# One-hot column keys moved from VectorE to ScalarE, with fewer picked rows done ahead of the build, in a two-block network on one core

## The diff under test

ScalarE makes `hotB` for all four tokens of a quad, VectorE makes only `hotA`. `cols_` is kept negated, so that Abs needs no scale. `BEFORE` goes from 250 to 178, so 72 of the picks move from ahead of the build to behind it.

```diff
-                BEFORE = 250
+                BEFORE = 178
...
-                            act.activation(cols_[:, n * P:(n + 1) * P], bank[0][:, 128:256], ACT.Copy)
+                            act.activation(cols_[:, n * P:(n + 1) * P], bank[0][:, 128:256], ACT.Copy, scale=-1.0)
...
                         def weighted_keys(q):
                             if q >= 2:
                                 act.wait_ge(g_ps, q - 1)
-                            for u in range(2):
+                            for u in range(4):
                                 t = 4 * q + u
-                                act.activation(hotB[:, q % 2, u, :], cc("iota"), ACT.Abs, bias=cols_[:, t:t + 1],
-                                               scale=-1.0).then_inc(a_far, 1)
-                            for u in range(2):
+                                act.activation(hotB[:, q % 2, u, :], cc("iota"), ACT.Abs, bias=cols_[:, t:t + 1]).then_inc(a_far, 1)
+                            for u in range(4):
                                 t = 4 * q + u
-                                act.wait_ge(a_far, 2 * q + u + 1)
+                                act.wait_ge(a_far, t + 1)
                                 w = act.activation(hotB[:, q % 2, u, :], hotB[:, q % 2, u, :], ACT.Relu, bias=wts[:, t:t + 1],
                                                    scale=neg[:, t:t + 1])
                             w.then_inc(a_col, 1)
...
                             r = slice(4 * q, 4 * q + 4)
                             dve.tensor_tensor(hotA[:, q % 2, :, :], cc("iota").unsqueeze(1).to_broadcast([P, 4, P]),
-                                              rows_[:, r].unsqueeze(2).to_broadcast([P, 4, P]), ALU.is_equal)
-                            for u in (2, 3):
-                                t = 4 * q + u
-                                ins = dve.tensor_scalar(hotB[:, q % 2, u, :], cc("iota"), cols_[:, t:t + 1], wts[:, t:t + 1],
-                                                        ALU.is_equal, ALU.mult)
-                            ins.then_inc(v_hot, 1)
+                                              rows_[:, r].unsqueeze(2).to_broadcast([P, 4, P]), ALU.is_equal).then_inc(v_hot, 1)
```

## What the kernel has to compute

```python
def one(t):                                    # 128 tokens
    q = (t @ wq).reshape(TOKEN_BLOCK, PEER_HEADS, 2, PEER_DK // 2)
    s = jnp.einsum("thpd,hpnd->thpn", q, sub_keys)
    st, it = lax.top_k(s, 16)
    ...                                        # 16 best of 16 x 16 sums, for each of 8 heads
    e = jnp.take_along_axis(cidx, pos, axis=-1)      # row * 128 + column, 128 picks a token
    g = jax.nn.softmax(best, axis=-1)
    u = jnp.take(eu, e, axis=0)                # 16384 experts of 1024
    act = gelu(jnp.einsum("thkd,td->thk", u, t))
    return jnp.einsum("thk,thkd->td", g * act, jnp.take(ev, e, axis=0))
```

## Baseline

| | before |
|---|---|
| median of 3 runs | 3425.08 us (3419.05 to 3431.23) |
| profiled execution, own time | 3425.08 us |
| its span in the profile | 3423.2 us |
| TensorE busy | 3111.7 us (91%) |
| VectorE busy | 2355.1 us (69%) |
| ScalarE busy | 1121.3 us (33%) |
| GpSimd busy | 1057.5 us (31%) |
| picks, `u`: L2491 | 256 of mean 1246 ns |
| picks, `v`: L2497 | 254 recorded, of mean 1286 ns |
| `down`: L2354 | 1024 matmuls, 442.1 us |

### One profiled run, no edit

One profiled execution on the slowest core, in us unless ns is written; L12 is line 12 of the kernel. 1 busy time (PEld: TensorE's weight loads), 2 busy tenths in 40 slices (PEclk: granted clock), 3 DMA queues, 4 the chain that ended last, 5 costly groups with the idle time before them and its releaser, 6 DMA issues. The chain is left out here.

```text
span 3423.2 us, 48390 instructions
## 1 busy us (share of the span) xinstructions
PE 3111.7 (91%) x17340; PEld 2550.8 (75%) x17340; DVE 2355.1 (69%) x4543; ACT 1121.3 (33%) x2140; POOL 1057.5 (31%) x712
## 2 busy tenths in 40 slices
PE   9999999999989999388067999998989999999998
PEld 8788889987778888377056444445878999998887
DVE  7554647668745999755699655555774988975555
ACT  5344424543422111011045100002544444444554
POOL 4556118300000344645643545443004930000000
PEclk9999999999989999789555899998989999999999
DMA  7666855531123899899866899995314544445554
GB/s 272 226 235 233 297 188 194 168 131 65 50 81 135 305 338 330 305 349 386 272 193 181 319 388 389 385 380 206 107 47 149 180 158 148 147 156 194 192 194 139
DMA packets 211819, 754.16 MB, mean 220 GB/s; under 512 B 23456, under 2 KB 29216, under 8 KB 211616
## 3 DMA queue, kind: packets, MB, share of 16 engines
q1 hardware_dynamic: 135184, 480.59, 40.1%
q0 software_dynamic: 73728, 268.47, 22.1%
q10 hardware_dynamic: 2704, 2.38, 0.2%
HBM read 748.20 MB, written 1.05 MB: 219 GB/s over the span
## 5 line engine op out<-in xcount | busy, mean ns | idle before, releaser
L2292 POOL DMA_INDIRECT ring_hi<-in_u_rows,arena x256 | 293.2, 1145 | 748.7 <-DVE arena L2583 385.2
L275 PE MATMUL bank<-H,ring 128*128 128x256 f32 x2304 | 500.9, 380 | 5.5 <-ACT arena L2434 2.8
L275 PEld LDWEIGHTS bank<-H,ring 128*128 128x128 f32 x2304 | 438.7, 191 | 66.7 <-ACT arena L2434 3.2
L2497 DVE SCALAR_TENSOR_TENSOR H<-ring_hi,arena,H 128x1024 f32<-128x1024 f32 x254 | 326.6, 1286 | 222.7 <-DMA ring_hi<-in_v_rows,arena 219.5
L2354 PE MATMUL bank<-ring,arena 128*128 128x512 f32 x1024 | 442.1, 595 | 1.4 <-DVE arena L2602 1.4
L290 POOL TENSOR_TENSOR ring_r<-ring,ring_hi_r 128x1024 fp32r<-128x1024 f32 x133 | 321.2, 2417 | 362.5 <-ACT ring_hi_r L284 362.4
L2491 DVE CUSTOM_DVE_ANT_1 ring_hi<-ring_hi,H 128x1024 f32<-128x1024 f32 x256 | 318.0, 1246 | 101.8 <-DMA ring_hi<-in_u_rows,arena 100.3
L2354 PEld LDWEIGHTS bank<-ring,arena 128*128 128x128 f32 x1024 | 195.4, 191 | 247.5 <-issue 245.8
L2292 POOL DMA_INDIRECT ring_hi<-in_v_rows,arena x256 | 291.6, 1139 | 274.5 <-DVE H L2497 243.1
L284 ACT ACTIVATE ring_hi_r<-ring 128x1024 fp32r<-128x1024 f32 x235 | 247.4, 1056 | 299.1 <-PE bank L302 247.0
L2908 ACT ACTIVATE ring_hi_r<-ring 128x1024 fp32r<-128x1024 f32 x260 | 275.4, 1059 | 167.4 <-PE bank L2846 167.2
(11 more groups left out here) (505 smaller groups left out, 6480.9 us busy)
## 6 DMA issues: line engine op xcount, KB each, us to landing
ring<-in_peer_u SPq DMA_DIRECT2D x256, 512.0 KB
ring<-in_peer_v SPq DMA_DIRECT2D x256, 512.0 KB
ring<-in_w_in SPq DMA_DIRECT2D x135, 512.0 KB
arena<-in_ada SPq DMA_DIRECT2D x96, 512.0 KB, 5.5
ring<-in_w_f SPq DMA_DIRECT2D x72, 512.0 KB
ring<-in_w_br SPq DMA_DIRECT2D x24, 512.0 KB
ring<-in_w_out SPq DMA_DIRECT2D x24, 512.0 KB
ring<-in_w_q SPq DMA_DIRECT2D x24, 512.0 KB
```

Of the source, the lines that this page charges most:

```text
L275: mm = pe.matmul(out_ap, col(n, kt), rhs(kt), start=(kt == 0), stop=(kt == KT - 1))
L2292: pool.indirect_dma_start(G[:, j % NH, :], None, rows, bass.IndirectOffsetOnAxis(ap=idx_u[:, c:c + 1], axis=0)).then_inc(g_in[j % NH], 16)
L2497: ins = dve.scalar_tensor_tensor(tokens(n), rows, act_[:, c:c + 1], tokens(n), ALU.mult, ALU.add)
```

## Expected

The prediction took ScalarE to bound the build and VectorE's lone picks to bound the layer's end. Terms -105 - 9 - 8 + 139 = +17 us, taken as +13 after hedges: 3438 us, range 3402 to 3465.

## Timing with the edit

The edit cost 0.58% of the run time.

The changed kernel took 3443.05 us (median of 7 runs, 3432.4 to 3452.67) against 3422.3 us (median of 7, 3417.35 to 3431.23) for the kernel before: a ratio of 1.0058, 95% interval 1.0039 to 1.0077. It is slower by about 20 us.

The account below looks back on a forecast made before the run.

Parts of the forecast that it names:

- The start of the build: At the up-projection's end: with 178 picks ahead, VectorE finishes them before 1616 us, so the build starts 105 us earlier.
- The build: Build of 64 quads: ScalarE becomes the limit at 2.72 us a quad, against 2.86 before; gains only 9 us.
- The hedge on the Relu: In the build on ScalarE: a Relu pitch nearer 0.30 us than about 0.38 takes some 15 us off the sum.
- sum of +17: Expert layer, first round: -105 (build start), -9 (build), -8 (old end behind TensorE), +139 (lone picks) make +17 us.
- The tail: Behind the build: of 270 picks left, 194 go beside the down-projection; 75 run alone at 1.85 us, 139 us.
- TensorE behind the idle: After the long idle behind the down-projection: a colder TensorE adds a little time, no size given.

## Looking back

### Why the prediction was right

**The main cause.** The changed kernel is about 20 us slower because it does too few of the picks ahead of the build. With 178 done, VectorE has nothing that the program lets it do until the up-projection ends; it waits 41.5 us for the first gate, and the gathers wait with it (the DMA share falls to 0.57). Those picks are then done when TensorE has nothing left, and the layer ends 143 us after TensorE's last matmul of the down-projection has started instead of 8. Of these 135 us, 104 are the idle stretch of TensorE that lay ahead of the build before; the other 31 are the price of the stand-still, and a build shorter by 9 us leaves a layer that is 22 us longer. With 16 picks more ahead of the build the wait shrank to 2.6 us and the kernel took 3412.72 us, 30 us less. With the picks moved alone, and the keys left on VectorE, it took 3455.31 us, 31 us more than the kernel before. The move of the keys to ScalarE is a gain, of some 13 us: alone it gave 3412.18 us against 3424.77.

**The number.** The prediction was 3438 us, 13 us more than before, and said slower with a chance of 0.55. The kernel took 3443.05 us, 21 us more than the 3422.3 us measured beside it. That is 0.6% (0.4% to 0.8% by the interval), so it is slower beyond the noise. It is also less than 2%; whoever calls two times within 2% the same has it as "same", to which the prediction gave 0.25, although its own 13 us lie within 2% too.

**The start of the build, right.** The prediction had the build start with the up-projection's end, 105 us earlier; it was 103.9 us earlier.

**The build, right.** The prediction took ScalarE for the new limit, at 2.72 us a quad (four Abs at a pitch of 0.30 us, four Relu at 0.38), and gave the build 9 us. The build became 8.8 us shorter, at 2.71 us a quad (1.18 for the Abs, 1.53 for the Relu), with ScalarE busy for 100.00 us of the 100 between 1650 and 1750 us. VectorE was to manage a quad in 2.35 us; it was busy for 91.77 of the same 100 us, which is 2.49 us a quad. As ScalarE's 2.71 us is more, this did not show in the time. The lines and operations of ScalarE in that kernel's trace:

```profile
L2427 ACT ACTIVATE arena<-arena,SM 128x128 f32<-128x128 f32 x256 | 104.6, 481 | 0.0
L2423 ACT ACTIVATE arena<-CS,arena 128x128 f32<-128x128 f32 x256 | 81.0, 388 | 0.0
```

A Relu is 93 ns longer than an Abs; in the program it takes both bias and scale from a column, and the Abs the bias alone. The pitch (0.295 and 0.383 us) is 93 ns below the mean length for the Abs and 98 ns for the Relu. The Trainium skill, page "ScalarE: Activation LUTs", section "What ACT_TABLE_LOAD costs", has such terms: 186 ns and 0.833 ns an element, about 93 ns more for each pointer operand, and an overlap of about 93 ns back to back. An estimate from that page's figures is 386 ns for an Abs of 128 columns and 479 ns for a Relu; the trace agrees, with 388 and 481, and with the 93 and 98 ns of overlap.

**The hedge on the Relu, wrong.** The prediction took 4 us off its sum of +17 for the chance that a Relu's pitch is nearer 0.30 us, which it priced at some 15 us. The pitch is 1.53 / 4 = 0.38, as the trace of before already showed (two Relu in 0.86 us, 0.48 us each). The price does not follow from its own numbers either: four Relu 0.08 us shorter in 64 quads are 20 us. The sum itself was nearer to the measured +21 us than the number that was given.

**The tail, right, a little short.** The prediction let 194 of the 270 picks go beside the down-projection at 2.27 us, and 75 alone at 1.85 us, 131 us net of the 8 us of before. By the trace 74 started when the down-projection was through, at some 1.92 us (73 in a window of 140 us), and the net was 134.8 us. The sum of the stages was thus forecast at +17 and was +22.0 in the layer.

**TensorE behind the idle, wrong but small.** The prediction allowed for a colder TensorE behind the long idle at the end. The granted clock was 0.51, the level of 1.2 GHz, in that idle stretch, but this cost nothing more than before. From the first transposes behind the layer to the first product of the next part took 21.87 us after and 21.86 us before: behind the short pause of 8 us the first 16 transposes ran at a granted clock of 0.50 too, and took the same 3.65 us. With the keys alone moved, where the pause was 1.7 us, they ran at 1.00 and took 1.94 us. The timelines of before, of after and of the keys alone:

```profile
2354.31 3.65 PE L2652 MATMUL bank<-CS,H 128*128 128x128 f32 x16 [7.57 <-PEq L318]
```

```profile
2368.14 3.65 PE L2646 MATMUL bank<-CS,H 128*128 128x128 f32 x16 [142.35 <-PEq L318]
```

```profile
2346.48 1.94 PE L2646 MATMUL bank<-CS,H 128*128 128x128 f32 x16 [1.65 <-PEq L318]
```

**What the prediction did not say.** Its sum has the loss in it, but not by name. It read as if all 72 picks that were moved added to the time behind the build. They did not: 56 of them only changed from one idle stretch of TensorE to another, as a pick alone costs 1.88 us ahead of the build and 1.92 us behind the down-projection. With 194 and with 250 picks ahead, the kernel took 3412.72 and 3412.18 us. Only the 16 below 194 were lost time: they gave up a place beside the up-projection, where they had lengthened nothing. (No number between 194 and 250, and none above 250, was run.) In the prediction's own numbers it stood there: the build was to begin 105 us earlier, and 105 / 1.85 is 57 picks and not 72.

**Where the two streams meet.** Beside the down-projection a pick takes 2.27 us (44 in 100 us) and not 1.9, while gathers and weight blocks together fill the DMA engines, at a share of 0.99 and 383 GB/s (between 2000 and 2100 us); alone the gathers reach 277 GB/s at a share of 0.83. The Trainium skill, page "Perfetto Trace Analysis", section "Optimization Strategy" under "Identifying Performance Opportunities", says that where the most contended engine changes over time, interleaving those regimes may help. The trace agrees: the picks that run beside TensorE's products are the ones that cost no time of their own, and the loss came with 16 of them taken out of that place.

### What to carry to other kernels

Where one engine has a stock of independent work that fills the gaps of another, moving work from one gap to another was neutral here; what counts is the work that runs beside the other engine. Before lowering how much is done ahead of a barrier, count how much fits up to the moment at which the other engine comes free, and stop there: here some 194 picks fit, with 178 the kernel was 30 us slower, and with 250 it was as fast as with 194. A change with two parts is worth two runs, since here a gain of some 13 us lay hidden under a loss of 31.

### What the runs showed of the hardware

Gathers of 512 KB through four buffers, with nothing beside them, went at 1.88 us each ahead of the build in the trace of before and at 1.92 us behind the down-projection in the trace of after (280 and 277 GB/s, shares of 0.84 and 0.83), although the DMA engines carried 389 GB/s where weight blocks came beside them (1569 to 1605 us, before). That the four buffers are the limit is argued from this and was not tried.
